# Tile 0's path to its first gather taken ahead of tile 1's in a two-block kernel, and its first experts handed over in parts

## The edit

Linear attention's output is split by tile: tile 0's comes first, then its turn, its output product (one half of the columns after the other; the two row blocks that come from memory attention go ahead of the rest), its norm (by halves) and head 0 of PEER. Tile 1's attention output, turn and output product fill PE's order behind them. Tile 1's turn, its heads 0 and 1 and the routing of head 1 of tile 0 move into the slots 0 to 7, and the tables for the later heads move some slots back. The routing of head 0 is written out: the expert of rank 0 is the pair of the two best keys and is handed over at once, ranks 1 to 7 next, ranks 8 to 15 last, and gathers 0, 1 and 8 wait for these in turn. The turned mix moves into the area of gather buffer 4, and gather 4 waits until the output product of tile 1 is done. The loads of two rows of constants move from ahead of the first gather to slot 12. ScalarE calls the square root once ahead of the squares. The core of the diff:

```diff
--- before.py
+++ after.py
+MIX_BUF = 4
...
+SECOND_HEAD = (3, 5, 7)
+HEAD_SLOTS = ((3, 7, 12), (10, 14, 18), (18, 22, 27), (25, 29, 33), (32, 36, 41), (39, 43, 47))
...
-    for h, slots in enumerate(((1, 3, 8), (4, 5, 10), (12, 14, 20), (16, 18, 23), (22, 25, 33), (28, 31, 36)), 2):
+    add(steps, 0, "second_turn")
+    for h in range(2):
+        add(steps, 1 + h, "tile_head", h)
+        add(steps, 5 + h, "tile_keys", h)
+    for h, slots in enumerate(HEAD_SLOTS, 2):
         add(steps, slots[0], "head", h, 0)
         add(steps, slots[1], "head", h, 1)
         add(steps, slots[2], "keys", h)
...
-    for g, slots in enumerate(((16, 18, 20), (29, 32, 35), (42, 46, 50)), 1):
+    for g, slots in enumerate(((21, 23, 25), (36, 39, 42), (50, 53, 56)), 1):
...
-    out += slots_of_rows(a["w_out_2"][0]) + slots_of_columns(a["peer_w_q_2"][0])
+    rows = slots_of_rows(a["w_out_2"][0])
+    out += rows[NK - 2:] + rows[:NK - 2] + slots_of_columns(a["peer_w_q_2"][0])
...
-        mixT = area(1024, NK, S)
+        mixT = area(8192, NK, S)
...
+                def gla_out(t, hp, pars):
+
+                    key = ("gla_o", 2 * t + hp)
+                    b = begin(key) if pars[0] == 0 else bank(key)
+                    for par in pars:
+                        n = 2 * t + par
+                        o = slice(par * CH, (par + 1) * CH)
+                        for i in range(2):
+                            h = 2 * hp + i
+                            vcol = slice(h * GDV, (h + 1) * GDV)
+                            last = par == 1 and i == 1
+                            mm(b[o, i * GDV:(i + 1) * GDV], attnT[o, t, h, :], gv[o, t, vcol], True, n == 0)
+                            if n:
+                                mm(b[o, i * GDV:(i + 1) * GDV], gq[0:GDK, h, n * CH:(n + 1) * CH],
+                                   state[0:GDK, n - 1, vcol], False, True, end=last)
...
+                for hp in range(2):
+                    gla_out(0, hp, range(2))
...
+            def out_rows(t, k, halves=range(2)):
+
+                at = (k + 2) % NK
+                if t == 0:
+                    w = ring_slot(out_slot + at)
+                else:
+                    w = wt["out"] = next_weights() if halves[0] == 0 else wt["out"]
+                for h in halves:
+                    key = (f"out0_{t}", h)
+                    b = begin(key) if at == 0 else bank(key)
+                    mm(b[:, :], mixT[:, k, t * P:(t + 1) * P], w[:, h * 512:(h + 1) * 512], at == 0, at == NK - 1,
+                       end=at == NK - 1)
...
+            out_slot = wt["n"]
+            wait_drained(pe, ("mem_value0", 2 * len(MEM_UNITS) - 2))
+            out_rows(0, NK - 2)
+            out_rows(0, NK - 1)
             turn_mix(0)
-            wait_drained(pe, ("mem_value0", 2 * len(MEM_UNITS) - 2))
+            out_rows(1, NK - 2, [0])
             wait_drained(pe, ("gla_mixT_0", 1))
-            out_tile(0, range(6))
+            for h in range(2):
+                for k in range(NK - 2):
+                    out_rows(0, k, [h])
+            out_rows(1, NK - 2, [1])
+            out_rows(1, NK - 1)
+            give_back()
+            gla_out(1, 0, [0])
+            pe.wait_ge(sem("x_half_ready"), 1)
+            turn_peer_half(0, 0)
+            gla_out(1, 0, [1])
+            pe.wait_ge(sem("x_ready"), 5)
+            turn_peer_half(0, 1)
+            gla_out(1, 1, range(2))
+            wait_drained(pe, ("xT_peer0_0", 1))
+            head_tile(0, 0, 0)
+            head_tile(0, 1, 0)
             turn_mix(1)
-            out_tile(0, range(6, NK))
+            head_tile_keys(0, 0)
             wait_drained(pe, ("gla_mixT_1", 1))
-            out_tile(1, range(6))
-            turn_peer_tile(0)
-            out_tile(1, range(6, NK))
+            for k in range(NK - 2):
+                out_rows(1, k)
             give_back()
-            for t in range(NT):
-                if t:
-                    turn_peer_tile(1)
-                wait_drained(pe, (f"xT_peer0_{t}", 1))
-                head_tile(0, 0, t)
-                head_tile(0, 1, t)
-                head_tile(1, 0, t)
-                head_tile_keys(0, t)
-                head_tile(1, 1, t)
-                head_tile_keys(1, t)
+            head_tile(1, 0, 0)
+            head_tile(1, 1, 0)
+            head_tile_keys(1, 0)
...
+            root(tmp_sq[:, GDV:GDV + 1], c("eps")[:, 0:1], 1.0, 0, "act_step")
...
+            turned_peer_half(0, 0)
+            gla_squares(2)
+            turned_peer_half(0, 1)
+            gla_squares(3)
+            head_tile(0, 0)
+            mix_turned(1)
+            head_tile_keys(0, 0)
+            gate_exp(0, 0, 0, 1)
+            head_tile(1, 0)
             norm_root(1, 1)
-            for h in range(2):
-                head_tile(h, 0)
-                head_tile_keys(h, 0)
-            turned_peer_tile(1)
-            head_tile(0, 1)
-            gate_exp(0, 0, 0, 1)
-            head_tile_keys(0, 1)
-            head_tile(1, 1)
-            head_tile_keys(1, 1)
+            head_tile_keys(1, 0)
...
+                if n == 0:
+                    pool.wait_ge(sem("first_expert"), 1)
+                elif n == 1:
+                    pool.wait_ge(sem("next_experts"), 1)
+                elif n == PK // 2:
+                    pool.wait_ge(sem("peer_experts"), ROUTE_NO[0, 0, 0])
+                elif (l, t, s) in ROUTE_NO:
                     pool.wait_ge(sem("peer_experts"), ROUTE_NO[l, t, s])
+                if n == MIX_BUF:
+                    wait_filled(pool, ("out0_1", 1))
+                if n == 12:
+                    for r in (8, 9):
+                        pool.wait_ge(sem("rows_used"), r - NROW + 1)
+                        load_row(pool, r)
...
+            def first_head():
+
+                half, lowest = PK // 2, -3.0e38
+                wait_drained(dve, ("peer_s0_0_0", 0))
+                keys = sc[0][:, 0:2, :]
+                left = rest[:, 0:2 * PN].rearrange("p (a n) -> p a n", a=2)
+                for q in range(2):
+                    done(dve.max(top_v[:, q, 0:half], keys[:, q, :]), "dve_step")
+                settle()
+                for q in range(2):
+                    done(dve.max_index(top_i[:, q, 0:half].bitcast(U32), top_v[:, q, 0:half], keys[:, q, :]), "dve_step")
+                settle()
+                step(dve.tensor_copy(top_f[:, 0:2, 0:half], top_i[:, 0:2, 0:half].bitcast(U32)))
+                step(dve.tensor_scalar(sel_a[:, 0, 0:1], top_f[:, 0, 0:1], float(PN), 0.0, ALU.mult, ALU.add))
+                step(dve.tensor_tensor(expert[0][:, 0:1].bitcast(U32), sel_a[:, 0, 0:1], top_f[:, 1, 0:1], ALU.add),
+                     "first_expert")
+                for q in range(2):
+                    done(dve.match_replace(left[:, q, :], top_v[:, q, 0:half], keys[:, q, :], lowest), "dve_step")
+                settle()
+                for q in range(2):
+                    done(dve.max(top_v[:, q, half:PK], left[:, q, :]), "dve_step")
+                settle()
+                for q in range(2):
+                    done(dve.max_index(top_i[:, q, half:PK].bitcast(U32), top_v[:, q, half:PK], left[:, q, :]), "dve_step")
+                settle()
+                step(dve.tensor_copy(top_f[:, 0:2, half:PK], top_i[:, 0:2, half:PK].bitcast(U32)))
+                flat = keys.rearrange("p a n -> p (a n)")
+                step(dve.tensor_tensor(flat.rearrange("p (a b) -> p a b", a=PK),
+                                       top_v[:, 0, :].unsqueeze(2).to_broadcast([P, PK, PK]),
+                                       top_v[:, 1, :].unsqueeze(1).to_broadcast([P, PK, PK]), ALU.add))
+                best, at = best_v[:, 0, :], best_j[:, 0, :].bitcast(U32)
+                step(dve.max(best[:, 0:half], flat))
+                step(dve.max_index(at[:, 0:half], best[:, 0:half], flat))
+                ranks_to_experts(0, 0, 0, 1, half, "next_experts")
+                others = rest[:, 0:2 * PN]
+                step(dve.match_replace(others, best[:, 0:half], flat, lowest))
+                step(dve.max(best[:, half:PK], others))
+                step(dve.max_index(at[:, half:PK], best[:, half:PK], others))
+                step(dve.tensor_tensor(gate_w[0][:, 0, :], best, best[:, 0:1].to_broadcast([P, PK]), ALU.subtract),
+                     "peer_shifted")
+                ranks_to_experts(0, 0, 0, half, PK, "peer_experts")
+                normalised_gates(0, 0, 0, 1)
...
+            def first_sum():
+
                 for h in range(2):
-                    cols = slice((2 * hp + h) * GDV, (2 * hp + h + 1) * GDV)
-                    done(dve.scalar_tensor_tensor(mixin[:, t, cols], bank(("gla_o", i))[:, h * GDV:(h + 1) * GDV],
-                                                  stat[:, 32 + 2 * i + h:33 + 2 * i + h], grs[:, t, cols], ALU.mult,
-                                                  ALU.mult), "drained_by_dve" if h else "dve_step")
-                if hp:
-                    settle()
```

(136 more changed lines are left out.)

47 lines of the change are left out of this document (20 added, 27 removed).

## What the kernel has to compute

```python
# layer 0 of the second block, for 256 tokens of width 1024
o = _gla(q, k, v, log_a)                       # 4 heads, value width 192, chunks of 64 tokens
o = o * lax.rsqrt(jnp.mean(jnp.square(o), axis=-1, keepdims=True) + HEAD_NORM_EPS)
mix = silu(r) * (o.reshape(B, S, GLA_V_WIDTH) * a_norm_g)        # width 768
mo = _mem_attn(qm, km, vm)                                       # width 256
y = jnp.concatenate([mix, mo], axis=-1) @ w_out
x = _layer_norm(DN_ALPHA * x + y, ln_mix_g, ln_mix_b)
# _peer
q = (xt @ w_q).reshape(T, 8, 2, 128)
s = jnp.einsum('thpe,pne->thpn', q, sub_keys)                    # 2 x 128 scores for each head
top_s, top_i = lax.top_k(s, 16)
cand = (top_s[:, :, 0, :, None] + top_s[:, :, 1, None, :]).reshape(T, 8, 256)
best_s, best_j = lax.top_k(cand, 16)
expert = idx_a * 128 + idx_b                                     # idx by best_j // 16, best_j % 16
gate = jax.nn.softmax(best_s, axis=-1)
h = jnp.einsum('td,thkd->thk', xb, u[eb])
out = jnp.einsum('thk,thkd->td', gelu(h) * gb, v[eb])
x = _layer_norm(DN_ALPHA * x + out, ln_ffn_g, ln_ffn_b)
```

## Where the time went without the edit

| what | value |
|---|---|
| time, median of 3 runs | 2112.43 us (2109.63 to 2114.2) |
| the profiled execution: its own time | 2107.17 us |
| its span | 2105.3 us |
| PE, DVE, ACT, POOL busy | 90%, 65%, 42%, 28% |
| gathers (software queue) | 547.19 MB, 63.1% of 16 DMA engines' span |
| weights and rows (first hardware queue) | 164.64 MB, 20.6% |
| first gather issued | 653.22 us |

### Profiler output for the unedited kernel

How to read it: one execution, slowest core, us unless ns; L and a number is a source line. 1 busy time by engine, 2 the same in 40 slices (tenths; PEclk the granted TensorE clock), 3 DMA queues, 4 the chain that set the end, 5 groups by cost and what they waited for, 6 DMA issues and landing times. The chain is left out here.

```text
span 2105.3 us, 24476 instructions
## 1 busy us (share of the span) xinstructions
PE 1894.0 (90%) x7948; PEld 1175.9 (56%) x7948; DVE 1375.3 (65%) x2921; ACT 884.8 (42%) x2396; POOL 580.0 (28%) x548
## 2 busy tenths in 40 slices
PE   8999899999997998778999998879999989788776
PEld 8887668887956664333466535436764445332222
DVE  8877566666736678887534655786565578854444
ACT  4757454444622333433324632443354334433332
POOL 0001100000002343444433343333333434444331
PEclk9999999999999999988999999999999999999999
DMA  6532455544538999999999999999999999999997
GB/s 258 220 121 102 142 190 196 184 178 164 217 116 321 394 414 421 421 421 414 421 421 421 419 421 422 417 417 413 421 414 395 421 421 421 416 420 422 422 421 315
DMA packets 99625, 714.49 MB, mean 339 GB/s; under 512 B 11056, under 2 KB 11184, under 8 KB 13872
## 3 DMA queue, kind: packets, MB, share of 16 engines
q0 software_dynamic: 76032, 547.19, 63.1%
q1 hardware_dynamic: 23040, 164.64, 20.6%
q10 hardware_dynamic: 432, 1.16, 0.1%
HBM read 711.89 MB, written 1.05 MB: 339 GB/s over the span
## 5 line engine op out<-in xcount | busy, mean ns | idle before, releaser
L1369 PE MATMUL bank<-arena 128*128 128x512 f32 x2048 | 981.9, 618 | 174.4 <-ACT arena L1970 173.6
L2310 DVE SCALAR_TENSOR_TENSOR arena<-arena,x_tok 128x1024 f32<-128x1024 f32 x512 | 619.0, 1226 | 481.3 <-DMA arena<-peer_uv,arena 475.1
L2093 POOL DMA_INDIRECT arena<-peer_uv,arena x512 | 557.5, 1089 | 879.6 <-PE bank L1369 797.4
L1369 PEld LDWEIGHTS bank<-arena 128*128 128x128 f32 x2048 | 376.2, 195 | 668.7 <-issue 342.8
L1963 ACT ACTIVATE arena<-arena 128x1 f32<-128x1 f32 x512 | 103.3, 202 | 842.8 <-DVE arena L2310 841.7
L860 PEld LDWEIGHTS bank<-xT,weight_ring 128*128 128x128 f32 x1632 | 212.9, 192 | 45.6 <-issue 37.6
L860 PE MATMUL bank<-xT,weight_ring 128*128 128x128 f32 (+1 forms) x1632 | 222.1, 290 | 1.6 <-DVE xT L2117 0.9
L1970 ACT ACTIVATE arena<-arena 128x128 f32<-128x128 f32 x512 | 197.8, 386 | 0.6
L1957 ACT ACTIVATE arena<-const_tile,arena 128x128 f32<-128x128 f32 x512 | 198.1, 387 | 0.0
L860 PE MATMUL bank<-x_low_high,z_high 128*128 128x512 f32 (+1 forms) x480 | 135.6, 351 | 2.5 <-issue 2.4
L1131 PE MATMUL bank<-x_split,w_split 128*128 128x512 f32 x704 | 129.0, 342 | 2.6 <-DVE x_split L2589 2.6
(11 more groups left out here) (276 smaller groups left out, 1896.3 us busy)
## 6 DMA issues: line engine op xcount, KB each, us to landing
weight_ring<-weights SPq DMA_DIRECT2D x155, 1024.0 KB
arena<-peer_uv,arena POOLq DMA_INDIRECT x512
row_ring<-rows_in POOLq DMA_DIRECT2D x10, 512.0 KB, 4.3
const_tile<-consts POOLq DMA_DIRECT2D x1, 1849.0 KB, 9.7
x_tok<-x_in SPq DMA_DIRECT2D x2, 512.0 KB, 4.3
memT<-memT_in POOLq DMA_DIRECT2D x1, 1024.0 KB, 8.0
const_tile<-weights POOLq DMA_DIRECT2D x1, 1024.0 KB, 5.0
row_ring<-rows_in ACTq DMA_DIRECT2D x2, 512.0 KB, 8.2
```

What stands on the lines that cost most here:

```text
L1369: ins = pe.matmul(b[:, :], diag[n % DIAGS], gbuf[n % GBUF][:, 1, h * 512:(h + 1) * 512], start=n % P == 0, stop=n % P == P - 1)
L2093: pool.indirect_dma_start(gbuf[n % GBUF].rearrange("p a d -> p (a d)"), None, peer_uv, bass.IndirectOffsetOnAxis(ap=expert[t][:, s:s + 1]. ...
L2310: dve.scalar_tensor_tensor(u, u, 1.0, x[:, t, :], ALU.mult, ALU.mult, accum_out=hdot[:, s:s + 1])\
```

## A guess before measuring

It took DMA engines as the bound from the first gather on; 35.0 us idle plus a 1.9 us dip less 18 us still idle gave about 19 us, taken as 17: 2095 us, between 2087 and 2105.

## Timing with the edit

Change in run time: -0.27%.

| | kernel before | changed kernel |
|---|---|---|
| time, median | 2112.62 us (16 runs, 2106.8 to 2114.78) | 2105.74 us (16 runs, 2103.26 to 2109.97) |
| ratio | 1 | 0.9973, 95% interval 0.9964 to 0.9982 |
| profiled execution: own time, span | 2107.17, 2105.3 us | 2109.55, 2107.8 us |
| first gather, from the start of linear attention's output | 60.6 us | 39.3 us |
| gather 8, from the same start | 77.7 us | 66.7 us |

The change made the kernel faster by 0.27%, 5.7 us by the ratio (the two medians lie 6.9 us apart), about a third of what was forecast. The median, 2105.74 us, lies just above the forecast's range.

The account below looks back on a forecast made before the run.

Parts of the forecast that it names:

- the kernel is DMA-bound from the first gather on: Whole gather stream: DMA share 1.01 at 418 GB/s between 700 and 1900 us, so only vanished idle DMA time counts.
- the early path ends near 622 us: Ahead of the slots: the first gather leaves at about 622 us instead of 653.22.
- the slots from 640 us: Start of slot 0: VectorE begins the slots near 640 us instead of 663.90.
- about 18 us stay idle: Before the first gather: DMA idle from about 600 to 622 us, less a weight pair, remains.
- 35.0 + 1.9 - 18 = 19 us: Idle DMA time at 600 to 653 us, plus the dip at 690 to 700 us, less what stays idle.
- tile 0's output product: Early path: needs half of 24 matmuls that took 10.54 us; its sum possible near 608 us instead of 620.52.
- the 11 that were allowed: Early path from tile 0's sum near 608 us to its scores near 619 us instead of 642.21.
- 3 and 21: Behind scores near 619 us: rank 0's expert two to three us later instead of 11, slots near 640 us.
- VectorE begins the slots in time for buffer 0 to come free before the queue runs dry: First slots: early gathers and weights occupy DMA about 25 us; slots near 640 us free buffer 0 in time.
- The 2 us kept back for small gaps: First slots: gain taken as 17 instead of 19 us, for weight loads and PE work pushed there.
- the way to the other side: Slots 0 to 7 and later tables: late buffers lose the 19 us and some 5 more, 2118 us; slower 0.03.

## Afterwards

### Why the prediction was wrong, and what sets the gain

The kernel runs as a stream of 512 gathers of 1.07 MB through eight buffers, and the change brings the first of them forward. Gather n fills a buffer, slot n uses it, and gather n + 8 waits until it is free. Times are counted from the start of linear attention's output; the lead is what the DMA engines had carried by a time beyond the kernel before, in us at 421 GB/s. It was forecast to save 17 us (2112.4 to 2095, range 2087 to 2105); it took 2105.74 us and saved 5.7 us by the ratio (0.9973, 0.9964 to 0.9982).

**The main cause of the gain: the time at which slot 0 begins, and with it buffers begin to come free.** It moved by 13.8 us (from 71.3 to 57.5 us), and gather 8, the first that needs a used buffer, by 11.0 us (77.7 to 66.7). It came ten us later than forecast (57.5 against 47.4), so the lead reached 8.5 us instead of 19, and five of these were lost again by 260 us. Two opposite runs isolate it from the time of the first gather. With the first gather held back by 11.5 us (and the seven behind it by 6 to 7) the ratio was 0.9979, no difference from 0.9973 that the runs can tell, and the lead at 90 us was 4.7 us in both; with the slots alone held back by 9.9 us and the first gather left early it was 1.0014, 8.5 us slower than the changed kernel and slower than the kernel before, and the lead at 90 us was -0.3 us. So the 21.3 us by which the first gather moved, and the handing over in parts, mostly let eight buffers fill sooner and wait longer. The beginning of slot 0 does not set the size alone: in the run with the slots held back it still came 3.9 us ahead of the kernel before (67.4 against 71.3). That run has the later tables too, and its lead went from 1.8 to -3.2 us between 190 and 260 us, as the changed kernel's went from 8.5 to 3.4. Its clock was also at the lower level for 17 us instead of 10.2 around slot 0, and no run parts that from the delay.

Point by point:

- *That the kernel is DMA-bound from the first gather on, so that the gain is the idle DMA time that disappears and not the move of the first gather.* Right in the main: the share is 1.01 between 700 and 1900 us of both traces, and 21.3 us of move made a lead of 6.9 us in bytes at 60 us after the start. Between 70 and 90 us it did not hold: the DMA engines had 349 GB/s there, as buffers came free too slowly.
- *That the early path ends near 622 us, with the slots from 640 us, so that about 18 us stay idle and the lead is 35.0 + 1.9 - 18 = 19 us.* This is the step that failed. Counted from the start of linear attention's output, at 592.6 us in that trace, the forecast was 29.4 us for gather 0 and 47.4 for slot 0; measured were 39.3 and 57.5, ten us later each, and the lead at 190 us was 8.5 us, ten us less than 19. The first mis-sized term was tile 0's output product. It was taken as half of a group of 24 TensorE records that lasted 10.54 us; but all 24 were tile 0's, six row blocks of its eight, times two halves of the columns, times two records for each product. So the term was 5.3 us too small. In the changed kernel the other two row blocks (8 records, 3.70 us) did run ahead, but these 24 stand in the path whole: they begin at 608.0 us of the trace, and behind them the sum came at 20.1 us after the start instead of 15.4. The Trainium skill, "FP8 and Floating Point Precision", section "TensorE Precision Notes", has true FP32 make four passes through the array; by that, an estimate of 4 x 512 columns at 2.4 GHz is 0.85 us for a product, and this trace agrees with 10.54 / 12 = 0.88 us. The other five us lie between product and scores: 16.6 us (20.1 to 36.7) against the 11 that were allowed without a sum of terms. About half of them is TensorE's order: the turned x was drained at 627.1 us of the trace, but TensorE first made 3.81 us of tile 1's attention output (16 records), and began head 0 (32 records, 3.84 us) at 629.7. Behind the scores the forecast held: 2.6 us from there to gather 0 and 20.8 us to slot 0, against 3 and 21.
- *That VectorE begins the slots in time for buffer 0 to come free before the queue runs dry.* For buffer 0 this held, since gather 0 and slot 0 came ten us late together: gather 8 waited 12.46 us for its buffer, but the DMA share was 1.00 from 42 to 72 us. It did not hold for the buffers behind it: gathers 9 to 11 left over 5 us apart where one is 2.5 us of transfer, the DMA engines had 349 GB/s between 70 and 90 us, and the lead fell from 8.3 to 4.7 us there. The 2 us kept back for small gaps were too few for that.
- *That the later tables could delay the slots* (named as the way to the other side, with 5 us beyond the loss of the gain). Partly true. VectorE stopped 6.27 and 4.95 us (at 161 and 202 us) for keys which ScalarE drained in the slot in which they were read, and the lead fell from 8.5 to 3.4 us between 190 and 260 us. In two runs in which VectorE read the keys of heads 4 to 7 two to four slots later, so that both stops vanished, the lead held from 190 to 230 us (6.0 and 5.9, 9.0 and 8.9), where the changed kernel lost 3.9. The later tables put alone on the kernel before won 3.3 us by 190 us and lost 5.2 by 260, for a ratio of 1.0007 (0.9996 to 1.0017). Yet they can't simply go: with nearly the old tables on the changed kernel it was 0.999 (0.998 to 1.0), as TensorE fell behind in the first slots.

What stays open is whether those stops cost time at the end. With the routing spread so that they vanished, the trace kept 7.7 us of lead at 260 us, 4.3 us more than the changed kernel, and the timed runs were the same (0.9972, 0.9958 to 0.9985). In that trace 2.0 us of the lead went between 260 and 880 us, and 2.7 us between 880 and 1480 us, most of it by 980 us, where TensorE is busy without a gap for some 80 us and had just had 20 us at a mean clock of 0.83. The run in which the first gather waited for all 16 experts had the same stretch at 0.83 and fell from 1.1 to -1.9 us in lead. That these falls come with the clock is seen in two traces; that they ate the gain of the timed runs was not shown. The interval of that ratio, 2.8 us to either side, also leaves room for a small gain.

### What to carry to other kernels

In a stream through a fixed number of buffers, an earlier first transfer only fills them sooner; look for the first transfers that wait for a used buffer, and move what frees it. Count records of a group against the loop in the source before halving one: a product can have more than one. And when work is pushed to later slots, look at the distance in slots between producer and consumer: without it an engine that runs in order stops with all that stands behind it, though here taking the stops away did not show in the time.

### What the runs showed of the hardware

- The instructions ahead of the change, the same in all kernels, took between 591.5 and 598.5 us in the eight traces, and the times of one kernel spread over 6.7 us (2103.26 to 2109.97). This pair of spans (2105.3 and 2107.8 us) tells the wrong sign.
- POOL can wait for a buffer while the DMA engines are still busy: it waited 12.46 us for buffer 0 (54.2 to 66.7 us), and their share was 1.00 from 42 to 72 us; they ran short only behind that (0.93 and 349 GB/s from 70 to 90 us).
- TensorE's clock went to its lower level (1.2 GHz) in its idle time around slot 0. In the changed kernel TensorE idled 3.83 us up to 655.87 us, and from 655.0 us the granted clock was 0.50 for 10.2 us; with the slots begun ten us later, and 10.34 us of idle time between, it was 0.50 for 17 us (first line the changed kernel, second line that run):

```profile
655.00:665.20 10.20, 6.55 (x17) 4.09 (x18) 9.86 (x29) 4.71 (x12) 0.00 (x0) 0.50 1.01 423
...
648.80:665.80 17.00, 5.38 (x12) 3.09 (x13) 16.03 (x41) 4.84 (x12) 0.00 (x0) 0.50 0.83 348
```
